# Convolved queries, keys and values: lengths summed into eight short rows, inverses spread by DMA, the scaling one tile later among the taps

## What was changed

The squares are summed two tiles later, after the first quarter of the projection of tile n + 2. In place of four matmuls with 128 columns of ones there are eight with a matrix of 128 x 8 that has ones in one column alone; together they leave the 1040 sums in eight rows of 130, in the last bank of the tile between. Root and reciprocal are of 8 x 130. Two DMAs, one after the other on the queue of the sync engine, write the reciprocals to memory and read them back as 128 equal rows of 1040. The scaling of tile n comes between the first and the second tap of tile n + 2. The buffers of the convolved tile and of the stored tile are three, that of the inverse two, and the weight loads take turns with the new DMAs on the same queue. TensorE waits for the copy of tile n, not for its root, ahead of tile n + 2.

```diff
 def stage_conv_qkv(nc, K, hT, W, G, beta):
     TAPS = 4
     N = META + SEQ
+    N_ROW = 8
+    RUN = N // N_ROW
     tiles = [(name, i) for name in ("gq", "gk", "gv") for i in range(HEADS)]
     scale = {"gq": P ** -0.5, "gk": 1.0}
     with ExitStack() as ctx:
         copied, conved, silued, squared, norm_done, rooted, inverted, ready, ready_v, stored, step, padded = semaphores(
             nc, K, "cv_copied", "cv_conved", "cv_silued", "cv_squared", "cv_norm_done",
             "cv_rooted", "cv_inverted", "cv_ready", "cv_ready_v", "cv_stored", "cv_step", "cv_padded")
-        g_turned, g_out, g_stored = semaphores(nc, K, "cv_g_turned", "cv_g_out", "cv_g_stored")
+        g_turned, g_out, g_stored, inv_out = semaphores(nc, K, "cv_g_turned", "cv_g_out", "cv_g_stored", "cv_inv_out")
+        inv_in = semaphores(nc, K, "cv_inv_in0", "cv_inv_in1")
+        chosen, = semaphores(nc, K, "cv_chosen")
         N_COL = N_CHUNK * HEADS
         g_rows = ctx.enter_context(nc.sbuf_tensor("cv_g_rows", [N_COL, 2, P], FP32))
         g_banks = [K.ps[0:N_COL, 6 + r, QUART + 4:QUART + 4 + P] for r in range(2)]
         cin = ctx.enter_context(nc.sbuf_tensor("cv_in", [P, 2, N + TAPS - 1], FP32))
-        cv = ctx.enter_context(nc.sbuf_tensor("cv_cv", [P, 2, N], FP32))
+        cv = ctx.enter_context(nc.sbuf_tensor("cv_cv", [P, 3, N], FP32))
         sq = ctx.enter_context(nc.sbuf_tensor("cv_sq", [P, 2, N], FP32))
-        inv = ctx.enter_context(nc.sbuf_tensor("cv_inv", [P, N], FP32))
-        st = ctx.enter_context(nc.sbuf_tensor("cv_st", [P, 2, LEN], FP32))
+        inv = ctx.enter_context(nc.sbuf_tensor("cv_inv", [P, 2, N], FP32))
+        st = ctx.enter_context(nc.sbuf_tensor("cv_st", [P, 3, LEN], FP32))
+        to_row = ctx.enter_context(nc.sbuf_tensor("cv_to_row", [P, N_ROW, N_ROW], FP32))
+        root = ctx.enter_context(nc.sbuf_tensor("cv_root", [N_ROW, 2, RUN], FP32))
+        short = ctx.enter_context(nc.sbuf_tensor("cv_short", [N_ROW, 2, RUN], FP32))
         w_v = K.dram["w_in_2"][0].rearrange("(k p) e -> p k e", p=P)
         n_norm = 2 * HEADS
...
         def quarters(x):
             return x.rearrange("p (b n) -> p b n", b=4)
+        def sums(m):
+            return K.ps[0:N_ROW, 4 * ((m + 1) % 2) + 3, 0:RUN]
         with nc.Block(no_gpsimd_drain=True) as block:
             @block.sync
             def _(sync):
-                for n, (name, i) in enumerate(tiles):
-                    at = COL[name] + i * P
-                    if n >= 2:
+                def load(n):
+                    if n < len(tiles):
+                        name, i = tiles[n]
+                        at = COL[name] + i * P
                         W.load(sync, n % 2, n // 2, w_v[:, :, at:at + P])
+                load(2)
+                load(3)
+                for m in range(n_norm):
+                    load(m + 4)
+                    row = K.scr["inv"][m % 2:m % 2 + 1, :]
+                    sync.wait_ge(inverted, m + 1)
+                    if m >= 2:
+                        sync.wait_ge(ready, m - 1)
+                    sync.dma_start(row.rearrange("a (j t) -> (a j) t", t=RUN), short[:, m % 2, :]).then_inc(inv_out, 16)
+                    sync.wait_ge(inv_out, 16 * m + 16)
+                    sync.dma_start(inv[:, m % 2, :], row.to_broadcast([P, N])).then_inc(inv_in[m % 2], 16)
             @block.tensor
             def _(pe):
                 def length(m):
...
+                    pe.wait_ge(squared, m + 1)
+                    pe.wait_ge(copied, m + 2)
+                    for j in range(N_ROW):
+                        last = pe.matmul(sums(m), to_row[:, j, :], sq[:, m % 2, j * RUN:(j + 1) * RUN], start=(j == 0),
+                                         stop=(j == N_ROW - 1))
+                    last.then_inc(norm_done, 1)
                 for r, x in ((0, G), (1, beta)):
                     last = pe.transpose(g_banks[r], x[:].rearrange("p c h -> p (c h)"), K.ident[:])
                 last.then_inc(g_turned, 1)
...
+                pe.wait_ge(chosen, 2)
+                for n in range(len(tiles)):
+                    if n == 1:
+                        pe.wait_ge(g_out, 2)
+                    if n >= 2:
+                        pe.wait_ge(copied, n - 1)
+                    if 0 <= n - 3 < n_norm:
+                        pe.wait_ge(rooted, n - 2)
+                    pe.wait_ge(W.split[n % 2], n // 2 + 2)
+                    for b in range(4):
+                        if b == 1 and 0 <= n - 2 < n_norm:
+                            length(n - 2)
+                        cols = slice(LEAD + b * QUART, LEAD + (b + 1) * QUART)
+                        for k in range(KD):
+                            last = three_products(pe, K.ps[:, 4 * (n % 2) + b, 0:QUART], W.part.hi[:, n % 2, k, :],
+                                                  W.part.lo[:, n % 2, k, :], hT.hi[:, k, cols], hT.lo[:, k, cols],
+                                                  k == 0, k == KD - 1)
+                    last.then_inc(W.done[n % 2], 1)
             @block.scalar
             def _(act):
+                def root_of(m):
+                    act.wait_ge(norm_done, m + 1)
+                    if m >= 2:
+                        act.wait_ge(inverted, m - 1)
+                    act.activation(root[:, m % 2, :], sums(m), ACT.Sqrt, bias=K.eps_rms[0:N_ROW, 0:1]).then_inc(rooted, 1)
                 act.wait_ge(g_turned, 1)
                 for r in range(2):
                     act.activation(g_rows[:, r, :], g_banks[r], ACT.Copy).then_inc(g_out, 1)
                 act.wait_ge(padded, 1)
...
+                for n in range(len(tiles)):
+                    act.wait_ge(W.done[n % 2], n // 2 + 2)
+                    if n >= 2:
+                        act.wait_ge(conved, n - 1)
+                    act.activation(quarters(cin[:, n % 2, TAPS - 1:]), banks(K.ps, n % 2), ACT.Copy).then_inc(copied, 1)
+                    if n + 2 < len(tiles):
+                        W.round(act, n % 2, n // 2 + 1)
+                    if 0 <= n - 1 < n_norm:
+                        root_of(n - 1)
+                    act.wait_ge(conved, n + 1)
+                    if n < n_norm:
+                        act.activation(cv[:, n % 3, :], cv[:, n % 3, :], ACT.Silu).then_inc(silued, 1)
+                        act.wait_ge(silued, n + 1)
+                        act.activation(sq[:, n % 2, :], cv[:, n % 3, :], ACT.Square).then_inc(squared, 1)
+                    else:
+                        act.wait_ge(stored, 16 * (n - 2))
+                        act.activation(st[:, n % 3, LEAD:], cv[:, n % 3, :], ACT.Silu).then_inc(ready_v, 1)
             @block.vector
             def _(dve):
-                for n in range(len(tiles) + 1):
-                    if n < len(tiles):
-                        name, i = tiles[n]
-                        c = 4 * ("gq", "gk", "gv").index(name) + i
+                def tap(n, k):
+                    name, i = tiles[n]
+                    c = 4 * ("gq", "gk", "gv").index(name) + i
+                    if k == 0:
                         dve.wait_ge(copied, n + 1)
...
+                        if 0 <= n - 3 < n_norm:
+                            dve.wait_ge(ready, n - 2)
+                        elif n - 3 >= n_norm:
+                            dve.wait_ge(ready_v, n - 2 - n_norm)
+                    else:
+                        dve.wait_ge(step, (TAPS - 1) * n + k)
+                    src = cin[:, n % 2, k:k + N]
+                    taps = param(K, "gd_conv_w_2", 12 * k + c)
+                    if k == 0:
+                        ins = dve.tensor_scalar(cv[:, n % 3, :], src, taps, None, ALU.mult)
+                    else:
+                        ins = dve.scalar_tensor_tensor(out=cv[:, n % 3, :], in0=src, scalar=taps, in1=cv[:, n % 3, :],
+                                                       op0=ALU.mult, op1=ALU.add)
+                    ins.then_inc(step if k < TAPS - 1 else conved, 1)
+                def invert(m):
+                    dve.wait_ge(rooted, m + 1)
+                    if m >= 2:
+                        dve.wait_ge(inv_out, 16 * m - 16)
+                    dve.reciprocal(short[:, m % 2, :], root[:, m % 2, :]).then_inc(inverted, 1)
+                def scale_by(m):
+                    dve.wait_ge(inv_in[m % 2], 16 * (m // 2) + 16)
+                    if m >= 3:
+                        dve.wait_ge(stored, 16 * (m - 2))
+                    dve.wait_ge(silued, m + 1)
+                    dve.wait_ge(squared, m + 1)
+                    dve.scalar_tensor_tensor(out=st[:, m % 3, LEAD:], in0=cv[:, m % 3, :], scalar=scale[tiles[m][0]],
+                                             in1=inv[:, m % 2, :], op0=ALU.mult, op1=ALU.mult).then_inc(ready, 1)
+                for n in range(len(tiles)):
+                    tap(n, 0)
+                    if 0 <= n - 2 < n_norm:
+                        scale_by(n - 2)
+                    for k in range(1, TAPS):
+                        tap(n, k)
```

(22 more changed lines are left out.)

## The computation

```
def l2norm(t):
    return t * lax.rsqrt(jnp.sum(t * t, axis=-1, keepdims=True) + EPS)
...
    proj = h @ w_in.astype(h.dtype)
...
    qkv = jax.nn.silu(causal_depthwise_conv(jnp.concatenate([gq, gk, gv], axis=-1), conv_w)).astype(f32)
    cq, ck, cv = jnp.split(qkv, [GD_HEADS * GD_DK, 2 * GD_HEADS * GD_DK], axis=-1)
    q_b = l2norm(heads(cq, GD_HEADS, GD_DK)) * (GD_DK ** -0.5)
    k_b = l2norm(heads(ck, GD_HEADS, GD_DK))
    v_b = heads(cv, GD_HEADS, GD_DV)
```

## Baseline

| what | value |
|---|---|
| time, median of 3 (lowest to highest) | 3206.33 us (3206.12 to 3207.98) |
| profiled execution: time, span | 3201.76 us, 3200.1 us |
| mean granted TensorE clock, share of full speed | 0.941 |
| this stage, by the first and the last instruction of its engines | 1706 to 1882 us |
| busy in 1778 to 1806 us (28 us): TensorE, VectorE, ScalarE, GpSimd | 26.48, 26.67, 15.66, 7.75 us |
| granted clock in 1721 to 1862 us | 1.00 |
| VectorE: first tap, each later tap (median), scaling | 762, 1302, 1243 ns |
| the same later taps, longest | 3456 ns |
| ScalarE: copy out of PSUM, silu, square, root, one table load | 1042, 1072, 1069, 1132, 1283 ns |
| TensorE's wait for the square ahead of a sum of squares | 9.4 us in 6 waits |
| GpSimd's wait for a store of 128 x 1152 after its issue of 0.9 us (queries) | 10.5 us in 4 waits, longest 2.9 us |
| load of 512 KB of weights, issue to landing, other stages of this kernel | 3.7 to 4.0 us |

### One profiled run, no edit

How to read it: one execution, slowest core, us unless ns; L and a number is a source line. 1 busy time by engine, 2 the same in 40 slices (tenths; PEclk the granted TensorE clock), 3 DMA queues, 4 the chain that set the end, 5 groups by cost and what they waited for, 6 DMA issues and landing times. The chain is left out here.

```text
span 3200.1 us, 36095 instructions
## 1 busy us (share of the span) xinstructions
PE 2844.3 (89%) x14309; PEld 2383.2 (74%) x14309; DVE 1561.3 (49%) x1580; ACT 1132.2 (35%) x1294; POOL 637.4 (20%) x551
## 2 busy tenths in 40 slices
PE   6997979999989986999879979998899199999993
PEld 5885758888868764888768969996678178888882
DVE  5897142222233443000023956664331489898986
ACT  5113031111122224121123523333122177878783
POOL 1000242222200004222102225555320201010102
PEclk9998999999999997999889978998898599999996
DMA  3111192212134402332131232221321399999995
GB/s 107 46 33 27 29 387 77 79 64 74 53 131 138 148 30 75 97 98 72 53 116 55 74 108 71 65 57 60 123 81 46 133 385 416 412 416 415 412 411 229
DMA packets 252240, 472.02 MB, mean 148 GB/s; under 512 B 16081, under 2 KB 178241, under 8 KB 226769
## 3 DMA queue, kind: packets, MB, share of 16 engines
q1 hardware_dynamic: 222016, 360.75, 31.8%
q0 software_dynamic: 21328, 78.48, 6.1%
q10 hardware_dynamic: 8769, 31.10, 2.4%
HBM read 378.73 MB, written 91.56 MB: 147 GB/s over the span
## 5 line engine op out<-in xcount | busy, mean ns | idle before, releaser
L3015 DVE TENSOR_TENSOR ex_w_lo<-xT,ex_w_hi 128x2048 fp32r<-128x2048 f32 x132 | 302.2, 2290 | 60.9 <-ACT ex_w_hi L2955 56.4
L102 PE MATMUL ps<-hT_hi,ff_w_hi 128*128 128x512 f32 x704 | 276.4, 393 | 14.5 <-POOL hT_lo L218 14.5
L2955 ACT ACTIVATE ex_w_hi<-xT 128x2048 fp32r<-128x2048 f32 x132 | 252.9, 1916 | 102.1 <-PE ps L104 57.8
L104 PE MATMUL ps<-hT_hi,ff_w_lo 128*128 128x512 f32 x704 | 274.9, 390 | 0.0
L103 PE MATMUL ps<-hT_lo,ff_w_hi 128*128 128x512 f32 x704 | 274.9, 390 | 0.0
L102 PE MATMUL ps<-ex_w_hi,ex_X_hi 128*128 128x512 f32 x528 | 210.8, 399 | 7.0 <-DVE ex_X_lo L3020 7.0
L104 PE MATMUL ps<-ex_w_hi,ex_X_lo 128*128 128x512 f32 x528 | 207.7, 393 | 0.0
L103 PE MATMUL ps<-ex_w_lo,ex_X_hi 128*128 128x512 f32 x528 | 207.0, 392 | 0.0
L102 PE MATMUL ps<-hT_hi,ga_w_hi 128*128 128x512 f32 x448 | 176.6, 394 | 2.8 <-POOL hT_lo L218 2.8
L103 PE MATMUL ps<-hT_lo,ga_w_hi 128*128 128x512 f32 x448 | 176.2, 393 | 0.0
L104 PE MATMUL ps<-hT_hi,ga_w_lo 128*128 128x512 f32 x448 | 175.9, 393 | 0.0
(11 more groups left out here) (463 smaller groups left out, 6787.7 us busy)
## 6 DMA issues: line engine op xcount, KB each, us to landing
xT<-in_w_up_dram SPq DMA_DIRECT2D x66, 1024.0 KB, 9.1
ex_raw<-in_w_gate_dram SPq DMA_DIRECT2D x64, 1024.0 KB, 8.9
xT<-in_w_down_dram SPq DMA_DIRECT2D x64, 1024.0 KB, 9.5
scr_y<-ff_zero POOLq DMA_DIRECT2D x1, 24576.0 KB, 76.9
dn_w<-in_w_down_dram SPq DMA_DIRECT2D x44, 512.0 KB, 3.7
scr_y<-ex_yo POOLq DMA_DIRECT2D x33, 512.0 KB, 8.3
ga_w<-in_w_in_dram SPq DMA_DIRECT2D x28, 512.0 KB, 4.0
ff_w<-in_w_gate_dram SPq DMA_DIRECT2D x22, 512.0 KB, 3.9
```

The costliest lines, as they stand in the source:

```text
L102: pe.matmul(out, w_hi, x_hi, start=start, stop=False)
L104: return pe.matmul(out, w_lo, x_hi, start=False, stop=stop)
L2955: act.activation(w.hi[:, n % PART, :], raw[n % RAW], ACT.Copy).then_inc(rounded, 1)
L3015: dve.tensor_tensor(w.lo[:, n % PART, :], raw[n % RAW], w.hi[:, n % PART, :], ALU.subtract).then_inc(split, 1)
```

## On the chip

Change in run time: -0.34%.

The changed kernel takes 3196.45 us (median of 8 runs, 3193.12 to 3199.87) against 3208.24 us before (8 runs, 3206.12 to 3211.35) in the same comparison: a ratio of 0.9966 with a 95% interval of 0.9956 to 0.9976, so 7.7 to 14.1 us less. 3197 us was forecast.

A forecast was written before the change was run, and what follows sets the result against it. A loop of engines was taken to set the pace, after the change TensorE: 11 x 11.5 + 8 x 1.85 = 141.3 us instead of 151.5, 10.2 us less, minus one microsecond for the round trip; 3197 us, range 3192 to 3203.

The forecast's parts named there:

- That the stage was paced by waits, not by an engine: Stage with lengths, before: a loop of engines sets the pace; eight tiles cost 25.0 us over projection, 13.3 us of it sums.
- Some 11.7 us over projection and sums: Eight tiles with lengths, before: 11.7 us of waits for the square and for banks released late.
- That banks were also held back by the reciprocal, scaling and taps, and that relief of VectorE is part of the gain: Banks released late by root, reciprocal of 6.64 us, scaling, taps; VectorE's work falls from about 13 to under 9 us a tile.
- The new cost of a sum: TensorE, sum of squares: same 1040 columns in twice as many, narrower matmuls, 1.85 us a tile instead of 1.66.
- the 10.2 us that projection and sums alone gave: First to last copy: 11 x 11.5 + 8 x 1.85 = 141.3 us, where 151.5 us stood.
- The deduction for a tight round trip: One microsecond off the gain: reciprocal, DMAs, scaling, taps make 11 to 12 us against 13.35, 14 us in some tiles.
- The way to a slower kernel that was named, DMAs of 9 us: Two DMAs take 9 us, loop 15 to 17 us, TensorE and ScalarE wait in eight tiles; 3212 us; chance of slower 0.03.

## Afterwards

### Why the prediction was right, and where its reasons were not

**The cause.** Before, the pace of six of the eight tiles with lengths was a chain: copy of a tile out of PSUM, its four taps, silu, square, the sum of squares on TensorE, the last quarter of the next projection behind it, and the next copy. That chain took 15.0 to 15.2 us, and TensorE stood still in it for up to 1.65 us ahead of a sum. The change puts the sum half a projection later, from ahead of the last quarter of the next tile's projection to behind the first quarter of the one after it. There the square had been ready for 4.1 to 6.3 us, the chain is gone, and the period is TensorE's own work. With the sum put back into its old place, and short rows, short reciprocal and late scaling kept, the kernel took 3221.6 us (ratio 1.0052 to the kernel before); there TensorE waited up to 2.7 us, because the scaling stands ahead of the later taps, and every second of the last six sums ran partly at a lower clock. With the sum moved, and sum, root and reciprocal at full width as before, it took 3193.7 us (0.9963), as good as the whole change (0.9966). The move is the gain.

What made the chain longer than TensorE's own work was a stretched tap. In the six tiles GpSimd's subtraction for the weights fell among the three later taps, which then took 6.0 us or more in place of 3.98; in the other two it ran beside the reciprocal, TensorE did not wait, and the tile took 13.26 us. By these rows the chain without the stretch is an estimated 13.0 us, just under the 13.26 us. Keeping the subtraction off the taps, with the sum in its old place, might therefore have brought as much; that was not run.

**That the stage was paced by waits, not by an engine: right.** Some 11.7 us over projection and sums were counted as waits. Against tiles without a wait, of 13.26 us, the eight tiles took 10.9 us too long. After the change there are no waits, TensorE is busy in 53.0 of 53 us, and the intervals without a sum kept their 11.5 us.

**That banks were also held back by the reciprocal, scaling and taps, and that relief of VectorE is part of the gain: wrong.** On VectorE the reciprocal of a tile came behind the taps of the next one, so it did not stand between a copy and its square. With the reciprocal of 6.64 us simply left out of the kernel before, it took 3205.3 us, ratio 1.0005. VectorE was 95% busy, and still what TensorE waited for was the square. Once the sum was moved, VectorE kept up even with the full reciprocal: busy in 52.7 of 53 us, 1.0 us a tile of it the stretch of a tap. The short rows buy room on VectorE (33.0 us busy of 53 in place of 52.7), which this stage does not use, and cost TensorE 0.3 us a tile.

**The new cost of a sum: too small.** 1.85 us a tile was forecast; 2.07 us was measured (period of 13.57 less 11.50), and 1.76 us by the same reading before. This is the term that was mis-sized: 8 x 0.22 = 1.8 us, about the distance from the 10.2 us that projection and sums alone gave to the 8.5 us that the stage gained. Part of it is the yardstick. The forecast started from 1.66 us, read from the start of a sum to the start of the next matmul; read so, the new sum takes 1.88 us, close to the 1.85. But the change from one kind of matmul to the other also delays the first start of the sum (0.21 us for 0.12) and the second start of the projection behind it (0.22 us for 0.12, with the old sum 0.31), which that reading leaves out. I had put the growth down to twice as many matmuls. Four matmuls in place of eight left the period at 13.56 us; eight matmuls with weights of 128 columns in place of 8 brought it to 13.29 us (one run each). The narrow weights cost the time, at the two changes of width. The Trainium skill, TensorE: Matmul & The Clock Gate, section Step-by-step: what each phase is for, says that the queue pulls a weight load ahead of matmuls in flight, if the row groups do not conflict or the load goes to the background weight buffer, and that load time goes with the columns. The trace agrees for loads of equal width (they start under the running matmul); the record of one load grows with the columns, but not in proportion (89 ns for 8 columns, 190 ns for 128). At a change of width the load starts only with its own matmul, so that the shorter load went with the longer sum.

**The deduction for a tight round trip: the loop was as sized, its effect was not.** One microsecond was taken off because the loop of reciprocal, two DMAs, scaling and taps might take 14 us in some tiles. The load was issued 1.2 us after the store and landed 4.0 us later (median; longest 5.5 us), within the 5 to 6 us that were estimated, and once the loop did take 14.1 us: VectorE waited 1.2 us for the load, and the scaling behind it took 2.5 us. None of that reached TensorE, because the square of a tile was done 4.1 us or more before its sum. So the microsecond was taken off for nothing, and it made up for more than half of the 1.8 us by which the sums were sized too small. That the time came out within 1 us of the forecast is in this part luck. The way to a slower kernel that was named, DMAs of 9 us, did not arise: they took 5.2 us. What 9 us would have cost was not run.

**The total.** 9.2 us less was forecast. It is 8.5 us in the stage by the trace and 11.8 us between the medians with an interval from 7.7 to 14.1 us: the 8.5 us lie within it. The forecast started from 3206.3 us, where this comparison has 3208.2 us before, so that 3196.5 us lies nearer to the forecast 3197 us than the two gains do to each other. Whether some of the rest is real was not settled; in the single profiles the work ahead of the stage ended 5.4 us later and the work behind it took 2.4 us less.

### What to carry to other kernels

Before relieving the busiest engine, follow one wait of the engine that should never stop through its releasers and see whether the busy operation is in that chain: here VectorE, 95% busy, could lose half its work for nothing, while moving 1.7 us of TensorE's work to where its input had long been ready brought all of the gain. Then ask which link of that chain is longer than it need be: here it was a tap, stretched by another engine. When a change bundles a move with a cheaper form of the same work, run each alone; the cheaper form may be the part that costs. In this kernel, a narrower stationary matrix (the weights) between wide ones on TensorE was not cheaper.

### What the hardware showed that I had not expected

- Changing the width of the weights, from 128 columns to 8 or 4 and back, cost about 0.3 us a time in this stream: a sum cost 2.07 us a tile with 8 columns and 1.79 us with 128, for the same eight matmuls.
- A wait of TensorE of 1.65 us ahead of a sum left its granted clock at 1.00 (2.4 GHz). With the sum in its old place and waits of 2.7 us, every second of the last six sums ran partly at the lower level (mean 0.66 over the 5 us around one): 3.35 us for what took 1.95 us at the full clock. The sums between them, after waits as long, kept their 1.95 us.
- GpSimd's subtraction stretched a later tap (two inputs in SBUF) from 1.30 to 3.46 us and the first tap (one input) from 0.76 to 1.77 us; the reciprocal of 6.64 us never grew by more than 0.01 us, though a subtraction of 3.27 us ran into it. The Trainium skill, GPSIMD Engine Reference, section 1. Specifications, names instructions with two SBUF inputs or in a two-port mode as those that contend with GpSimd for its SBUF interfaces. The later taps agree with it, and the reciprocal, with one input, was spared. The first tap has one input too and was stretched, so by this rule it would run in a two-port mode, which no row here shows.
